# Second attention of a transformer block: keys and half of the queries produced channel-major

**Profile.** One profiled execution on the slowest core, in us unless ns is written; L12 is line 12 of the kernel. 1 busy time (PEld: TensorE's weight loads), 2 busy tenths in 40 slices (PEclk: granted clock), 3 DMA queues, 4 the chain that ended last, 5 costly groups with the idle time before them and its releaser, 6 DMA issues.

```text
span 1472.5 us, 18258 instructions
## 1 busy us (share of the span) xinstructions
PE 1418.7 (96%) x6958; PEld 1168.5 (79%) x6958; DVE 1075.8 (73%) x1461; ACT 729.7 (50%) x1110; POOL 74.3 (5%) x137
## 2 busy tenths in 40 slices
PE   8998999999998999999999999999999988999998
PEld 7886877888886888888778888788887777788886
DVE  4797565887878877766688777887777768785454
ACT  5546545544455444365564444544346765644442
POOL 8100000000000000010100000000000000000000
PEclk9999999999999999999999999999999999999999
DMA  7861434687856978734468888598783600576560
GB/s 271 295 203 58 166 121 172 229 310 263 289 195 228 319 263 290 246 115 150 163 232 305 286 285 275 180 331 288 259 314 127 205 16 1 186 259 227 178 208 29
DMA packets 189085, 314.18 MB, mean 213 GB/s; under 512 B 6896, under 2 KB 100440, under 8 KB 189000
## 3 DMA queue, kind: packets, MB, share of 16 engines
q1 hardware_dynamic: 148800, 232.87, 47.0%
q10 hardware_dynamic: 38408, 75.65, 14.1%
q0 software_dynamic: 1792, 4.51, 0.9%
HBM read 311.92 MB, written 1.07 MB: 213 GB/s over the span
## 4 chain that ended last, share of the span: by engine, by line
PE 82%; DVE 10%; ACT 5%; issue 2%; DMA 1%; POOL 0%; SPq 0%; POOLq 0%; ACTq 0%; DVEq 0%
PE ps L1210 25%; PE ps L1212 24%; PE ps L1211 24%; PE ps L1219 4%; DVE wlo L1166 2%; PE ps L1543 2%; DVE rmax L2409 1%; ACT whi L1147 1%; PE ps L1489 1%; DVE tmp L2077 1%; ACT sp L1912 1%; ACT pT L1920 1%; ACT tmp L1681 1%; ACT aT L1684 1%; DMA raw<-in_w_in 1%
## 5 line engine op out<-in xcount | busy, mean ns | idle before, releaser
L1166 DVE TENSOR_TENSOR wlo<-raw,whi 128x2048 fp32r<-128x2048 f32 (+2 forms) x168 | 381.5, 2275 | 117.5 <-ACT whi L1147 117.4
L1210 PE MATMUL ps<-whi,aT 128*128 128x512 f32 (+3 forms) x1000 | 398.5, 399 | 6.7 <-DVE aTl L2065 3.8
L1212 PE MATMUL ps<-wlo,aT 128*128 128x512 f32 (+3 forms) x1000 | 387.9, 388 | 0.0
L1211 PE MATMUL ps<-whi,aTl 128*128 128x512 f32 (+3 forms) x1000 | 387.3, 387 | 0.0
L1147 ACT ACTIVATE whi<-raw 128x2048 fp32r<-128x2048 f32 (+2 forms) x166 | 314.1, 1896 | 31.7 <-PE ps L1212 24.3
L1210 PEld LDWEIGHTS ps<-whi,aT 128*128 128x128 f32 x1000 | 188.2, 188 | 49.7 <-issue 9.1
L1212 PEld LDWEIGHTS ps<-wlo,aT 128*128 128x128 f32 x1000 | 187.9, 188 | 38.7
L1211 PEld LDWEIGHTS ps<-whi,aTl 128*128 128x128 f32 x1000 | 188.4, 188 | 34.1
L1854 ACT ACTIVATE hT<-ps 128x256 fp32r<-128x256 f32 (+1 forms) x102 | 42.2, 414 | 320.8 <-PE ps L1219 317.3
L1210 PE MATMUL ps<-whi,hT 128*128 128x512 f32 (+1 forms) x364 | 139.6, 385 | 1.7 <-ACT z L1829 1.7
L1212 PE MATMUL ps<-wlo,hT 128*128 128x512 f32 (+1 forms) x364 | 138.3, 382 | 0.0
(11 more groups left out here) (275 smaller groups left out, 1963.9 us busy)
## 6 DMA issues: line engine op xcount, KB each, us to landing
raw<-in_ff_w SPq DMA_DIRECT2D x176, 512.0 KB, 4.8
raw<-in_ff_w SPq DMA_DIRECT2D x44, 1024.0 KB, 5.2
qT<-in_ada_w ACTq DMA_DIRECT2D x36, 1024.0 KB, 7.0
pT<-in_ada_w ACTq DMA_DIRECT2D x36, 1024.0 KB, 7.6
raw<-in_w_up SPq DMA_DIRECT2D x16, 1024.0 KB, 5.6
raw<-in_w_down SPq DMA_DIRECT2D x16, 1024.0 KB, 5.2
raw<-in_w_in SPq DMA_DIRECT2D x9, 1024.0 KB, 8.5
raw<-in_w_ckv SPq DMA_DIRECT2D x8, 1024.0 KB, 5.0
```

The source lines that it names most:

```text
L1166: dve.tensor_tensor(lo_of(u), raw_of(u), hi_of(u).bitcast(F32), ALU.subtract).then_inc(w_lo, 1)
L1210: pe.matmul(out_ap, hi, w, start=start, stop=False)
L1211: pe.matmul(out_ap, lo, w, start=False, stop=False)
L1212: return pe.matmul(out_ap, hi, wl, start=False, stop=stop)
```

**Starting point.**

| | value |
|---|---|
| median of 3 runs | 1473.35 us |
| the profiled execution, its own time | 1474.25 us |
| its span in the profile | 1472.5 us |
| TensorE busy (matmul) | 1418.7 us, 96% |
| VectorE busy | 1075.8 us, 73% |
| ScalarE busy | 729.7 us, 50% |
| chain that ended last | TensorE 82%, VectorE 10%, ScalarE 5% |
| granted TensorE clock | 0.992 of full |

**Reference program.**

```python
def cross_attention(h, m, w_q, w_kv, w_o):
    Bn, S = h.shape[0], h.shape[1]
    q = (h @ w_q).reshape(Bn, S, CROSS_HEADS, CROSS_HEAD_DIM)          # 4 heads of 256
    kv = (m @ w_kv).reshape(Bn, m.shape[1], 2, CROSS_HEADS, CROSS_HEAD_DIM)
    k, v = kv[:, :, 0], kv[:, :, 1]
    s = jnp.einsum('bshd,bmhd->bhsm', q, k).astype(jnp.float32) * CROSS_HEAD_DIM ** -0.5
    p = jax.nn.softmax(s, axis=-1)
    o = jnp.einsum('bhsm,bmhd->bshd', p.astype(v.dtype), v).reshape(Bn, S, D_MODEL)
    return o @ w_o

x = x + cross_attention(rms_norm(x, g_cross), rms_norm(mem, g_mem), w_cq, w_ckv, w_co)
```

**Change tried.** The two key blocks of `w_ckv` are made with the weight stationary and stored channel-major in `zc`, where the scores read them. The second query block is made so too and stored in `qT`; the first query block is still made with tokens on partitions and is transposed in two rounds between the third and the fourth unit of `w_cq`, copied out by ScalarE. The stage `qk_cross` is gone. The scores wait for the store of the keys, and from the third group on for that of the second query block. One more step of the `ada` sum is placed at the second unit of `w_cq`.

```diff
                 if head and n_unit == 1 and flush == 3 and wide is None:
-                    ev += self.ada_unit()
+                    ev += self.ada_unit() + self.ada_unit()
...
-    p.linear(A["w_ckv"][0], D, 2 * D, "zc", "w_ckv", side=after_in, lhs="ha", inner={6: first_head})
+    p.linear(A["w_ckv"][0], D, 2 * D, "zc", "w_ckv", side=after_in, lhs="ha", inner={6: first_head},
+             blocks=[(c0, 512, "keys" if c0 < D else "zc") for c0 in range(0, 2 * D, 512)])
+    keys_done = p.last_fill
...
-    p.linear(A["w_cq"][0], D, D, "z", "w_cq", flush=3)
-    p.turned("qk_cross", 8, ["A", "D"] * 4)
-    attend("cross", list(p.keys_turned), A["w_co"][0], None, {4: first_half(), 5: early(0), 6: rest_then_early})
+    def turn_q_cross():
+        p.turned("q_cross", 2, "A", freed=p.ada_n - 1)
+
+    p.linear(A["w_cq"][0], D, D, "z", "w_cq", flush=3, blocks=[(0, 512, "z"), (512, 512, "queries")], inner={2: turn_q_cross})
+    late_u = {0: keys_done, 2: p.last_fill}
+    attend("cross", list(p.keys_turned), A["w_co"][0], None, {4: first_half(), 5: early(0), 6: rest_then_early}, late_u=late_u)
...
+        def ckeys(c, n):
+
+            c += c // 4 * 4
+            return zcf[:, c:c + n, :]
...
-            elif kind == "qk_cross":
-                for r in range(4):
+            elif kind == "q_cross":
+                for r in range(2):
                     pair(z, 256 * r, qT[:, 2 * r:2 * r + 2, :])
-                for r in range(4):
-                    pair(zc, 256 * r, kz[:, 2 * r:2 * r + 2, :])
...
-                        if to == "conv":
+                        if to in ("conv", "keys", "queries"):
                             for c in range(2):
                                 cols = slice((2 * tt + c) * P, (2 * tt + c + 1) * P)
                                 for k in range(per):
                                     kc = c0 + k0 + k
                                     hi, lo = lhs[kc]
+                                    if b == 0 and (tt, c) == (0, 0):
+                                        wait_left(st, k0 + k, 0)
                                     last = three(bank[:, c * S:(c + 1) * S], wv[:, k, cols], wl[:, k, cols],
                                                  hi[:, kc, :], lo[:, kc, :], i == 0 and k == 0 and c == 0,
                                                  end and k == per - 1 and c == 1)
...
+                    if i in (st.get("late_u") or {}):
+                        wait_emptied(pe, U, lambda j: st["late_u"][i])
...
-                                    last = pe.matmul(sv[:, i, :], qT[:, 2 * (h0 + i) + c, q], kz[:, 2 * (h0 + i) + c, :],
+                                    last = pe.matmul(sv[:, i, :], qT[:, 2 * (h0 + i) + c, q], ckeys(2 * (h0 + i) + c, 1)[:, 0, :],
                                                      start=c == 0, stop=c == 1)
...
-                            if to == "conv":
+                            if to in ("keys", "queries"):
+                                c = n0 // P + 2 * tt
+                                dst = ckeys(c, 2) if to == "keys" else qT[:, c:c + 2, :]
+                                bank = bank.rearrange("p (a b) -> p a b", b=S)
+                            elif to == "conv":
...
             def turns_of(st):
+                if st["kind"] == "q_cross":
+                    act.wait_ge(ada_mid, (KC - 1) * st["freed"] + 5)
                 for t, dst in zip(st["rounds"], transposes(st)[1]):
```

More of the change, by code:

```diff
@@ L581, in attend_head, with attend @@
         p.stage("attend_head", which=which, **heads[which])
-    def attend(which, turned, w, gate, nest, k0=0, late=None):
+    def attend(which, turned, w, gate, nest, k0=0, late=None, late_u=None):
         head = heads.get(which, dict(ahead=0))
@@ L587, in attend @@
         p.stage("attend", which=which, turned=turned, groups=groups, nest=attention_turns(p, groups, nest),
-                head=which in heads, ahead=head["ahead"], late=late)
+                head=which in heads, ahead=head["ahead"], late=late, late_u=late_u)
     def first_half(n=None):
@@ L1623, in gate @@
                 turn(st["t"], [(mod[:, st["layer"], 8 * st["m"]:8 * st["m"] + 8], 0, P)])
-            table = dict(params=params, edge=edge, edge_post=edge_post, gate=gate, norm_turn=norm_turn, linear=linear, mlp=mlp, qk1=turns_of, qk_cross=turns_of,
+            table = dict(params=params, edge=edge, edge_post=edge_post, gate=gate, norm_turn=norm_turn, linear=linear, mlp=mlp, qk1=turns_of, q_cross=turns_of,
                          q_mla=turns_of, k_mla=turns_of, q_nsa=turns_of, k_nsa=turns_of, w_nsa=turns_of,
@@ L1985, in _ @@
             table = dict(edge=edge, edge_post=edge_post, gate=gate, norm_stats=norm_stats, norm_rows=norm_rows, norm_split=norm_split,
-                         linear=linear, mlp=mlp, qk1=turns_of, qk_cross=turns_of,
+                         linear=linear, mlp=mlp, qk1=turns_of, q_cross=turns_of,
                          q_mla=turns_of, k_mla=turns_of, q_nsa=turns_of, k_nsa=turns_of, w_nsa=turns_of, o_T=o_T,
```

**After the run.** Run time stayed within half a per cent, down by 0.45%.

The kernel after takes 1468.12 us (median of 7 runs, 1464.57 to 1470.90), the kernel before, run beside it, 1474.44 us (7 runs, 1471.95 to 1476.21). The ratio is 0.9955, with a 95% interval of 0.9942 to 0.9967: about 6.6 us less (4.9 to 8.6).

A forecast was written before the change was run, and what follows sets the result against it. TensorE was taken to bound the kernel: 6.9 us won before the scores, less 1.3 us for the two key blocks, nets 5.6 us, giving 1467.7 us, between 1465.5 and 1470.3.

The forecast's parts named there:

- TensorE has nothing else to do in that stretch, so all of it is on the path: Between query product and scores, TensorE only waits and transposes, from 201.12 to 210.80 us, all of it on the path.
- The weight-stationary shape costs 0.64 us a block, 1.3 us for the keys: In the key and query products, each of three changed blocks takes 0.64 us more; the two key blocks cost 1.3 us.
- The two rounds left inside the query product cost 1.7 us: Two transpose rounds moved into the query product take about half of 3.48 us for sixteen transposes, so 1.7 us.
- The reduction ends at 203.4 to 203.9 us: Ahead of the scores, VectorE's ada reduction, which TensorE waits for, should end at 203.4 to 203.9 us; before, 203.4.
- the added `ada` step only reorders VectorE's work: In the query product, the extra step only reorders VectorE's work, which is busy from 192.95 us to the reduction's end.
- the strongest way to the other side: ScalarE's two copies delay the weight split, VectorE's split and reduction; scores stay near 210.8 us, total 1474.6 us; no separate chance.
- 6.9 us forecast for the stretch: Between query product and scores: the scores begin near 203.9 us instead of 210.80, 6.9 us won.

**Why the prediction was right, and which step of it missed.**

The main cause of the gain is that the eight rounds of transposes and copies no longer stand between the query product and the scores: the stretch from the second query block's first matmul to the first scores fell from 20.51 to 13.17 us, 7.3 us, and the keys' longer product gave 1.3 us back. Net 6.0 us by the traces, 6.6 us (4.9 to 8.6) by the times, 5.6 us forecast; the predicted 1467.7 us met 1468.12.

- **TensorE has nothing else to do in that stretch, so all of it is on the path: held.** With only the keys made channel-major the scores started 3.3 us earlier, with only the queries (and the added `ada` step) 3.8 us, with both 7.3. Up to the transposes of the first probabilities the keys alone kept only 1.5 of their 3.3 us, as their scores ran at half clock (granted clock 0.50), 7.75 us instead of 5.97 up to those transposes.
- **The weight-stationary shape costs 0.64 us a block, 1.3 us for the keys: held.** From the start of the key product to the first scores of the first attention it took 43.89 us instead of 42.63, 1.26 us more.
- **The two rounds left inside the query product cost 1.7 us: this term was mis-sized.** They cost 0.79 us. The forecast took half of a row of sixteen transposes that lasted 3.48 us in the kernel before; but that row held waits for the copies, and from 204 us on it ran at a granted clock of 0.50. The same sixteen in the same kernel, with TensorE kept at full clock by idle products ahead of them, took 2.69 us (203.91 to 206.60), waits of 0.25 and 0.15 us included. So the query product ended 12.5 us after its second block's first matmul, and not 13.4 us.
- **The reduction ends at 203.4 to 203.9 us, and the added `ada` step only reorders VectorE's work: the end held, the reading of the step was incomplete.** The reduction ends 13.11 us after the second query block's first matmul in both kernels. The step alone, put into the kernel before, changed nothing (ratio 1.0001), as VectorE had no gap. But within the change it is needed: `qT`, into which ScalarE copies the two rounds, still holds an `ada` weight until VectorE has summed it. Without the step the copies wait for that term, the next weight split waits behind the copies, and VectorE idles for 2.17 us ahead of the reduction. The ratio was then 0.9987 (0.9966 to 1.0008) instead of 0.9955, so by the middle of that interval about 1.9 us of 6.6 were left. The forecast had named this path, ScalarE's copies ahead of the split, as the strongest way to the other side, and priced it at all 6.9 us of the stretch; it opens when the step is missing, and it then cost 2.25 us up to the scores and 2.27 us in them.
- **The clock was not in the forecast.** Before, TensorE waited 1.95 us and its transposes then ran mostly at half clock. With the 1.95 us filled by idle products the kernel before starts its scores 0.94 us earlier: so much of the 7.3 us is the clock, and 6.4 us is the rest. The whole change waits 0.53 us and kept its clock. The change without the step waits 2.79 us, and its first scores ran at half clock for another 2.27 us; filling that wait brought the 2.27 us back.

The overestimate of the two rounds (0.9 us) did little harm, because the reduction and not the product ends last: the scores start 0.06 us after it (203.06 to 203.12). The forecast put them at 203.9; counted from the same matmul as before they came at 203.46, and this 0.44 us is the difference between 6.9 us forecast for the stretch and 7.3 measured. That the total fits so closely is in part luck: the measured start of the scores before, 210.80 us, had the clock's 0.94 us in it unseen, and nothing in the forecast said why the scores after would keep the full clock. In the whole change TensorE still waits 0.53 us for the reduction; whether more `ada` steps ahead of the flush would remove that wasn't tried.

**What to carry to other kernels.**

Where TensorE stands and transposes between a product and its use, produce the operand in the layout that the use wants by swapping which side is stationary; here it cost 0.12 us for 256 columns against 0.227 us for 512, 6% of a block, and the time from the product's last matmul to its use fell from 9.68 to 0.81 us. Before you move a copy into a product, look at what the copying engine's next instructions feed: as ScalarE and VectorE took theirs in program order here, one late wait was passed on to a split, a reduction and then TensorE (here 2.17 us of idle VectorE and scores 2.25 us later). Price a moved instruction from a row without waits in it and at full clock, and count a wait on TensorE dearer than its length where the matmuls behind it show the lower clock.

**What the runs showed of the hardware.**

A wait of 1.95 us on TensorE was followed by a granted clock of 0.50 in the kernel before, with only the added step and with only the keys channel-major; in the change without the step the clock fell to 0.50 within a wait of 2.79 us. With a wait of 0.53 us, in the whole change and with only the queries channel-major, it did not fall. Where idle products filled the wait down to 0.26 or 0.41 us, the clock stayed at 1.00 in all windows from 199 to 217 us.

Such a wait doesn't have the same outcome in each execution. The wait of 1.69 us ahead of the first attention's scores, equally long in all eight traces, came with a fall to 0.50 in three of them (with only the added step, without the step, and before with TensorE kept busy later on) and with 1.00 in the other five. One of 2.34 us in the last attention came with 0.50 in seven and with 1.00 in one. So the four falls at the longer waits and none at the shorter, in one execution each, show a tendency and not a rule.

The low clock cost 0.94 us in the kernel before, where transposes bound partly by their copies followed the wait, and 2.27 us in the change without the step, where 24 score matmuls did. It also lasted longer in the second case, about 6.7 us (206.7 to 213.4) against about 3.4 us (204.0 to 207.4), and the runs don't separate the two.

The start-to-start distance of 0.12 us at 256 columns and 0.227 us at 512 lies some 10% and 5% above 109 and 216 ns, an estimate by the formula for the isolated gap at full clock that "TensorE: Matmul & The Clock Gate" of the Trainium skill gives under Back-to-back issue gap. Here a weight load goes with every matmul, and the measured distances decide.
